# A first stage that makes 1536 value columns in order, and one modulation unit between the two streams' turns at each stage end

## The chip, the cores and the metric

One core of a Trainium2 chip. The metric is the device time in microseconds of one launch, the median over the runs. Everything is float32 at the interface; the products are made in float32 by splitting each operand into a rounded part ("hi") and the rest ("lo") and adding three products (hi·hi, hi·lo, lo·hi).

## The reference, cut to what matters

Two streams of 128 tokens (prompt and sample), D = 2048, go through two layers: neighbourhood attention with an MLP, then gated linear attention with an MLP. Each of the four sub-layers is modulated by a condition vector:

```python
m = silu(cond) @ w_ada + b_ada               # (6 * D) per layer: shift, scale, gate, twice
h = rmsnorm(x, g) * (1 + scale) + shift      # before each sub-layer
q, k, v = split(h @ w_qkv)                   # layer 0: 2048 -> 3 * 2048, 16 heads of 128
x = x + gate * rmsnorm(sublayer(h), g2)
```

The outputs are both streams, the prompt's new keys and values of layer 0, and the final states of layer 1. With 256 token rows the work is mostly reading 0.6 GB of weights once and multiplying by them.

## The kernel before, in words

**Units.** Weights come in slabs of 2048 x 256 (2 MB), each in two halves of 1 MB that SP loads into the two buffers of `RAW`. ACT rounds a half into `WHI` (`split_hi`, L1531), DVE subtracts it into `WLO` (`split_lo`, L1776) and so frees `RAW`; `WHI` and `WLO` have four slots. TensorE multiplies in one of three forms:

- `features_out` (L1232, L1233): the weights stand in the array and the tokens stream, 512 columns for hi and 256 for lo. Queries and keys are made so.
- `tokens_out` (L1241 to L1243): the tokens stand, and 256 weight columns stream, three times. The attention's values are made so.
- `out_half` (L1300 to L1302): the tokens stand, 512 weight columns stream, three times. A unit here is 512 rows x 512 columns, 24 matmuls, and two units do the work of one slab. All stages with a 2048-wide output are made so.

**Modulation units.** The 2 x 12288 columns of `w_ada` are 96 blocks of 256 columns. The first 16 blocks (layer 0's first shift and scale) are the first stage's. The other 80 are spread over the later stages, one "modulation unit" each (`ada_rows`, L1259): 32 small matmuls on 2 MB of weights in `ADW` into PSUM bank `ROWB`, a copy by ACT (`ada_row`) and two small stores by ACT's queue (`store_row`). Before each stage end the rows are fetched back, summed and transposed. SP loads a unit's 2 MB when the previous unit has been used.

**First stage (layer 0).** It runs in eight steps t (four groups j of 512 columns, scale then shift). A step needs four row tiles of 1 MB in four buffers `FIRST[v]` (`load_first`, L1101); a tile is loaded again as soon as TensorE has used it (`first_used`). TensorE's `first_rows` (L1414) uses a tile, ACT copies the row, `first_select` (L1424) turns it. When scale and shift of group j are there, ACT and DVE modulate that group of the tokens, split it into `HM` and raise `h_ready`. TensorE then runs `first_unit(j, u)` (L1438, L1439) with this group on 768 query columns, in six PSUM banks that stay open over all groups. At the very start TensorE waits for the tokens and their norm and turns them (`turn_first`, L1376) before the first row tile is used.

**Attention stage.** `ORDER` lists the remaining 21 slabs: K and V of pairs 0 to 2, then Q, K and V of pairs 3 to 7. A slab has four quarters (two halves, two banks). Between quarters TensorE runs one modulation unit (not in the last slab) and pieces of at most one head: turning its keys, scores, turned probabilities, outputs. Heads go with a V slab and the slab behind it (`HEAD_AT`); the last two heads go with the last slab. GpSimd stores new keys and values and loads the cached ones.

**Output stages and stage ends.** The output projections run as four slabs n of 512 columns. In the last slab the prompt half goes ahead of the sample half. At the stage end each stream gets its norm (`both_norms` on DVE, `finish_stage` on ACT), TensorE turns it quarter by quarter (`turn_stream`, L1376) into two PSUM banks per stream, ACT modulates the prompt's part and DVE the sample's (L1942), and the next stage's `HM` groups are made (L1686, L1960). `turn_rest` is what TensorE does from the prompt's third quarter on.

**Order.** Each engine has its own list of instructions and runs it in order; semaphores tie them. The order of the loads on SP is written out by hand.

Of the kernel before, what the change touches and what calls it, by code (L numbers as in the profile page):

```python
# [76 lines left out]
def build_program(nc, x_prompt, x_sample, cache_na_k, cache_na_v, state_gla, c, c_ctx, w_ada, b_ada, norm_g,  # L77
# [12 lines left out]
    with ctx:  # L90
# [72 lines left out]
        FB = 6  # L163
        FN = FB * P
        FU = 2 * FN
# [4 lines left out]
        M_REST = M_QKV0 + FB // 2  # L170
# [9 lines left out]
        A_WO0 = A_QKV0 + M_WO0 - M_REST - 1  # L180
        A_MLP0 = A_WO0 + NB
        GU = 2 * NB + 1
        A_QKV1 = A_MLP0 + HID_GROUPS * GU
        A_WO1 = A_QKV1 + 2 * NB
        A_MLP1 = A_WO1 + NB
        A_END = A_MLP1 + 2 * NB
# [48 lines left out]
        PROMPT_TB, SAMPLE_TB = [psum[4], psum[6]], [psum[5], psum[7]]  # L235
# [15 lines left out]
        PLAN_WO, PLAN_V = ((0,), (1,), (2, 3), ()), ((0, 1), (2, 3), (4, 5), (6, 7))  # L251
        PLAN_MLP = {GU: ((0,), (1,), (2, 3), (4,)), 2 * NB: ((0,), (1,), (2,), (3,))}

        def out_units(g, n, a, per):
# [4 lines left out]
        FLUSHES = [(A_QKV0, 32, A_WO0), (32, A_MLP0, A_MLP0), (A_MLP0, 64, 64), (64, 80, A_WO1), (80, A_MLP1, A_MLP1),  # L259
                   (A_MLP1, A_END, A_END)]  # L260
# [13 lines left out]

        def evacuated(m0, n, b):
# [8 lines left out]
        HEAD_AT = {SLAB_OF["V", h // 2] + h % 2: h for h in range(TAIL)}  # L284
# [7 lines left out]
        VR = [RING[:, 1024 + 512 * j:1536 + 512 * j].rearrange("p (s n) -> p s n", s=2) for j in range(2)]  # L292
        KCACHE = [RING[:, 2048 + DH * p:2048 + DH * p + DH] for p in range(2)]
# [15 lines left out]
        newv_out = [sem("newv_out0"), sem("newv_out1")]  # L309
        scores_done, negmax_ready, exp_done = sem("scores_done"), sem("negmax_ready"), sem("exp_done")  # L310
        probs_ready, probs_turned, probt_ready = sem("probs_ready"), sem("probs_turned"), sem("probt_ready")
        kcache_in = [sem("kcache_in0"), sem("kcache_in1")]
        vcache_in = [sem("vcache_in0"), sem("vcache_in1")]

# [3 lines left out]
        def attention_tensor(pe, unit, feature_body, token_body, ada_rows):  # L318
# [40 lines left out]
            def outputs(h):  # L359
                j, p = h // 2, h % 2  # L360
                pe.wait_ge(probt_ready, NA_H if h >= TAIL else h + 1)
                pe.wait_ge(bank_free, na_evacuated("V", j))
                pe.wait_ge(vcache_in[p], 16 * (j + 1))
                pe.wait_ge(o_copied, min(h, TAIL))
                o, v = OUT_B[h], VR[j % 2]
                d = slice(DH * p, DH * p + DH)
                mm(o[:, 0:TOK], v[:, 0, d], PROBT[h][:, 0:P], start=True, stop=True)
                mm(o[:, TOK:T2], v[:, 1, d], PROBT[h][:, P:2 * P], start=True, stop=False)
                return mm(o[:, TOK:T2], VCACHE[p], PROBT[h][:, 2 * P:3 * P], start=False, stop=True)

            def between(r):
                h, before = HEAD_AT.get(r), PROBS_AT.get(r)

                def point(q):
# [15 lines left out]
                    if r == LAST:  # L390
                        if q == 0:
                            keys(TAIL)
# [20 lines left out]
        def attention_scalar(act, split_hi, ada_row, store_row):  # L413
# [20 lines left out]
            def turned_probs(h):  # L434
# [3 lines left out]
                if h == NA_H - 1:  # L438
                    act.wait_ge(newv_out[0], 16 * (NA_H // 4))
                actv(PROBT[h], PROBT_B[h][:, 0:3 * P], ACT.Copy).then_inc(probt_ready, 1)  # L440

            def o_hi(q):
                act.wait_ge(o_copied, 4 * q + 4)
                actv(O_HI[:, 4 * q:4 * q + 4, :], OQ[:, 4 * q:4 * q + 4, :], ACT.Copy).then_inc(sem("o_hi"), 1)

            for r in range(SLABS):
# [4 lines left out]
                heads = (TAIL, TAIL + 1) if r == LAST else () if h is None else (h,)  # L451
                for x in heads:
# [4 lines left out]
                if r < LAST:  # L457
                    store_row(A_QKV0 + r)
# [10 lines left out]
        def attention_vector(dve, split_lo, evacuate, halves):  # L469
# [27 lines left out]
            def evacuate_slab(r):  # L497
                kind, j = ORDER[r]
                if kind == "V":
                    if j > 1:  # L500
                        dve.wait_ge(newv_out[j % 2], 16 * (j // 2))
# [29 lines left out]
        def attention_pool(pool):  # L531
# [7 lines left out]
            for h in range(2):  # L539
                load_key(h)  # L540
                load_value(h)
            for h in range(NA_H):
# [4 lines left out]
                if h % 2:  # L547
                    pool.wait_ge(newk_staged, h + 1)
                    pool.dma_start(new_na_k[0, 0, h - 1:h + 1].rearrange("h t d -> t h d"),
                                   NEWK.rearrange("p (h d) -> p h d", h=2)).then_inc(newk_out, 16)  # L550
                    pool.wait_ge(bank_free, na_evacuated("V", j))
# [505 lines left out]
        def _(sp):  # L1057
# [35 lines left out]
            def load_first(t):  # L1093
# [3 lines left out]
                for v in range(4):  # L1097
                    if t:
                        sp.wait_ge(first_used, 4 * (t - 1) + v + 1)
                    src = w_ada[0, 4 * P * v:4 * P * (v + 1), col:col + FC].rearrange("(c p) n -> p c n", p=P)  # L1100
                    sp.dma_start(FIRST[v], src).then_inc(first_in[v], 16)  # L1101

            def load_first_weights(j):

                m = j + 1
                for u in range(2):
                    sp.wait_ge(lo_done, m * 2 + u + 1)
                    row = FC * j + 2 * P * u
                    src = wq0[row:row + 2 * P, 0:FN].rearrange("(c p) n -> p c n", p=P)
                    sp.dma_start(RAW[:, u, 0:FU].rearrange("p (c n) -> p c n", c=2), src).then_inc(raw_in[u], 16)  # L1110

            sp.sem_inc(raw_in[0], 16)
            sp.sem_inc(raw_in[1], 16)
# [11 lines left out]
            for j in range(4):  # L1125
                load_first(2 * j)
                load_first_weights(j)
                load_first(2 * j + 1)
# [6 lines left out]
            for r in range(1, SLABS):  # L1135
                load_slab(M_REST + r, wq0, 0, na_column(*ORDER[r]))
                if r < LAST:
                    load_ada(A_QKV0 + r, 0, (A_QKV0 + r) * UC)
# [6 lines left out]

            for n in range(YN):
# [1010 lines left out]
```

## Time and profile before

| | |
|---|---|
| median of 3 runs | 2587.89 us (2587.22 to 2588.99) |
| profiled execution, time / span | 2585.63 / 2583.5 us |
| TensorE matmul busy | 2517.4 us (97%) |
| weight loads of TensorE busy | 2049.2 us (79%) |
| DVE busy | 1364.8 us (53%) |
| ACT busy | 1050.7 us (41%) |
| GpSimd busy | 116.5 us (5%) |
| granted TensorE clock, mean | 0.989 |
| read from memory | 623.90 MB, 245 GB/s over the span |

The times below are microseconds from the start of the span. A busy TensorE is not TensorE at its peak: matmuls overlap, so the step from one start to the next is what a matmul costs. A granted clock of 1.00 is 2.4 GHz and 0.50 is 1.2 GHz.

### The profile page before, as it was taken

To read this page: it belongs to the slowest core of one execution; us is meant where nothing else is said; L and a number is where in the kernel's file an instruction comes from. 1 tells how busy PE (TensorE), PEld (TensorE's weight loads), DVE (VectorE), ACT (ScalarE), POOL (GpSimd) and SP (SyncE) were. 2 spreads that over 40 slices of the span, in tenths; PEclk is the share of its full clock that TensorE was granted. 3 is DMA by queue.
4 is the path that set the end of the run, shared out by engine and by line. 5 is a ranking of instruction groups with operands and counts; after the bars stand their busy time and mean duration, and the time that the engine had idled before them with its cause. 6 is when DMAs were issued, how large, how long until landed. Compare 5 with 4: busy or idle time off the path is not lost.

```text
span 2583.5 us, 38232 instructions
## 1 busy us (share of the span) xinstructions
PE 2517.4 (97%) x15138; PEld 2049.2 (79%) x15138; DVE 1364.8 (53%) x1504; ACT 1050.7 (41%) x1150; POOL 116.5 (5%) x167
## 2 busy tenths in 40 slices
PE   6899999999999999999999999999999999999998
PEld 3488888778878878878777777897787888888887
DVE  1244445476536536535555454565765465564665
ACT  3234334363433423323443365484633343333342
POOL 0021000000000000000000022200000000000000
PEclk8899999999999999999999999999999999999999
DMA  8989998758878888887796954458588656555554
GB/s 323 378 275 289 301 291 288 275 184 267 283 264 266 277 270 260 271 276 252 263 317 220 315 176 167 143 196 295 180 261 289 213 179 214 163 195 195 183 197 174
DMA packets 499594, 634.58 MB, mean 246 GB/s; under 512 B 12209, under 2 KB 384737, under 8 KB 498209
## 3 DMA queue, kind: packets, MB, share of 16 engines
q1 hardware_dynamic: 490752, 608.46, 70.6%
q0 software_dynamic: 6400, 23.31, 2.6%
q8 instruction: 77, 1.26, 0.2%
q10 hardware_dynamic: 2336, 1.31, 0.2%
q14 instruction: 29, 0.23, 0.0%
HBM read 623.90 MB, written 9.13 MB: 245 GB/s over the span
## 4 chain that ended last, share of the span: by engine, by line
PE 85%; DMA 7%; DVE 4%; ACT 2%; issue 1%; POOL 0%; SPq 0%; ACTq 0%; DVEq 0%
PE PS L1232 22%; PE PS L1300 11%; PE PS L1301 11%; PE PS L1302 11%; PE PS L1233 11%; PE PS L1259 5%; PE PS L1241 2%; PE PS L1243 2%; PE PS L1242 2%; DVE WLO L1776 2%; DMA ADW<-in_w_ada 2%; DMA RAW<-in_w_o_na 2%; DMA RAW<-in_w_o_gla 2%; DMA RAW<-in_w_mlp 1%; ACT WHI L1531 1%; PE PS L1376 1%
## 5 line engine op out<-in xcount | busy, mean ns | idle before, releaser
L1776 DVE TENSOR_TENSOR WLO<-RAW,WHI 128x2048 fp32r<-128x2048 f32 (+1 forms) x386 | 875.5, 2282 | 728.3 <-ACT WHI L1531 727.7
L1531 ACT ACTIVATE WHI<-RAW 128x2048 fp32r<-128x2048 f32 (+1 forms) x386 | 730.3, 1904 | 671.1 <-DMA RAW<-in_w_mlp 458.1
L1232 PE MATMUL PS<-HM,WHI 128*128 128x512 f32 x2464 | 877.8, 401 | 3.0 <-DVE HM L1960 1.4
L1233 PE MATMUL PS<-HM,WLO 128*128 128x256 f32 x2464 | 691.8, 281 | 0.0
L1232 PEld LDWEIGHTS PS<-HM,WHI 128*128 128x128 f32 x2464 | 463.7, 188 | 128.4 <-issue 15.4
L1233 PEld LDWEIGHTS PS<-HM,WLO 128*128 128x128 f32 x2464 | 466.0, 189 | 0.2
L1300 PE MATMUL PS<-WHI,HID 128*128 128x512 f32 x1152 | 453.3, 394 | 2.8 <-DVE WLO L1776 2.8
L1301 PE MATMUL PS<-WLO,HID 128*128 128x512 f32 x1152 | 449.1, 390 | 0.0
L1302 PE MATMUL PS<-WHI,HID 128*128 128x512 f32 x1152 | 448.8, 390 | 0.0
L1300 PEld LDWEIGHTS PS<-WHI,HID 128*128 128x128 f32 x1152 | 216.3, 188 | 59.9 <-issue 15.7
L1302 PEld LDWEIGHTS PS<-WHI,HID 128*128 128x128 f32 x1152 | 216.4, 188 | 45.3
L1301 PEld LDWEIGHTS PS<-WLO,HID 128*128 128x128 f32 x1152 | 216.5, 188 | 43.0
L1557 ACT ACTIVATE HID<-CB 128x256 f32 x128 | 48.5, 418 | 377.0 <-DVE CB L2041 376.8
L1300 PE MATMUL PS<-WHI,HM 128*128 128x512 f32 x384 | 158.1, 412 | 0.3 <-DVE WLO L1776 0.3
L1259 PE MATMUL PS<-ADW,CS 128*32 128x256 f32 x2560 | 154.7, 382 | 0.2 <-issue 0.2
L1301 PE MATMUL PS<-WLO,HM 128*128 128x512 f32 x384 | 149.9, 390 | 0.0
L1302 PE MATMUL PS<-WHI,HM 128*128 128x512 f32 x384 | 149.9, 390 | 0.0
L1241 PE MATMUL PS<-WHI,HM 128*128 128x256 f32 x512 | 149.9, 293 | 0.0
L1243 PE MATMUL PS<-WHI,HM 128*128 128x256 f32 x512 | 145.1, 283 | 0.0
L1242 PE MATMUL PS<-WLO,HM 128*128 128x256 f32 x512 | 145.0, 283 | 0.0
L1801 DVE TENSOR_REDUCE CB<-PS 128x256 f32<-128x512 f32 x128 | 87.0, 689 | 106.3 <-PE PS L1233 106.2
L1259 PEld LDWEIGHTS PS<-ADW,CS 128*32 128x32 f32 x2560 | 75.4, 110 | 63.1 <-issue 20.4
(234 smaller groups left out, 1881.5 us busy)
## 6 DMA issues: line engine op xcount, KB each, us to landing
RAW<-in_w_mlp SPq DMA_DIRECT2D x256, 1024.0 KB, 5.8
ADW<-in_w_ada SPq DMA_DIRECT2D x176, 1024.0 KB, 8.7
RAW<-in_w_qkv_na SPq DMA_DIRECT2D x42, 1024.0 KB, 6.1
RAW<-in_w_qkvg_gla SPq DMA_DIRECT2D x32, 1024.0 KB, 6.5
SCR<-in_w_ada SPq DMA_DIRECT2D x16, 1024.0 KB, 11.5
RAW<-in_w_o_na SPq DMA_DIRECT2D x16, 1024.0 KB, 6.8
RAW<-in_w_qkvg_gla SPq DMA_DIRECT2D x32, 512.0 KB, 4.7
RAW<-in_w_o_gla SPq DMA_DIRECT2D x16, 1024.0 KB, 7.0
```

The costliest lines, as they stand in the source:

```text
L1232: mm(bank[:, 0:2 * T2], hi[:, k, cols], act[:, kc, 0:2 * T2], start=first, stop=False)
L1233: return mm(bank[:, 0:T2], lo[:, k, cols], act[:, kc, 0:T2], start=False, stop=last)
L1241: mm(bank[:, 0:UC], xh, hi[:, k, :], start=first, stop=False)
L1242: mm(bank[:, 0:UC], xh, lo[:, k, :], start=False, stop=False)
L1243: return mm(bank[:, 0:UC], xl, hi[:, k, :], start=False, stop=last)
L1259: end = mm(ROWB[32 * j:32 * j + 32, 0:UC], CS[:, UKC * u + k, :], w[:, k, :], start=(u == 0 and r == 0), stop=(u == 1 and r == 1))
L1300: mm(bank, xh, hi[:, k, :], start=(kc == 0), stop=False)
L1301: mm(bank, xh, lo[:, k, :], start=False, stop=False)
L1302: end = mm(bank, xl, hi[:, k, :], start=False, stop=(kc == KC - 1))
L1531: actv(WHI[:, 2 * s + u, 0:n], RAW[:, u, 0:n], ACT.Copy).then_inc(hi_done, 1)
L1776: tt(WLO[:, 2 * s + u, 0:n], RAW[:, u, 0:n], WHI[:, 2 * s + u, 0:n].bitcast(f32), ALU.subtract).then_inc(lo_done, 1)
L1801: return nc.vector.reduce_sum(dst, bank.rearrange("p (h t) -> p t h", h=2), AX.X)
```

## The change

- The first stage makes 1536 value columns (heads 0 to 11) in place of 768 query columns, in the `out_half` form: twelve units of 512 x 512 (three per group), in the same six banks. The matrix tiles of a group are loaded in an order written out between the row tiles; each waits until its `RAW` buffer is free. The result is copied to `FIRST_V` by six DVE copies, and three GpSimd stores take the place of six of the eight value stores.
- `turn_first` comes after the first four row tiles, not before them.
- `ORDER` has 18 slabs: Q and K of pairs 0 to 5, then Q, K and V of pairs 6 and 7. Every slab has a modulation unit, the last one too. Heads go with slabs 2 to 15, the last two with the last.
- Three of the modulation units go between the prompt's and the sample's turns of the first three stage ends (`BETWEEN`), into bank 1. Counts: attention stage 20 to 18, attention output 4 to 6, first MLP 36 as before, value stage of layer 1 8 to 6, its output 4 as before, second MLP 8 to 7, stage ends 0 to 3.
- The sample's turned quarters have four banks in place of two.

```diff
-        ORDER = [(x, j) for j in range(3) for x in "KV"] + [(x, j) for j in range(3, NA_H // 2) for x in "QKV"]
+        ORDER = [(x, j) for j in range(NA_H // 2) for x in ("QK" if 2 * j < FIRST_HEADS else "QKV")]
-        HEAD_AT = {SLAB_OF["V", h // 2] + h % 2: h for h in range(TAIL)}
+        HEAD_AT = {h + 2: h for h in range(TAIL)}
...
-        PROMPT_TB, SAMPLE_TB = [psum[4], psum[6]], [psum[5], psum[7]]
+        PROMPT_TB, SAMPLE_TB = [psum[4], psum[6]], [psum[5], psum[7], psum[2], psum[3]]
+        BETWEEN_ROWB = psum[1]
-        PLAN_WO, PLAN_V = ((0,), (1,), (2, 3), ()), ((0, 1), (2, 3), (4, 5), (6, 7))
+        PLAN_WO0, PLAN_WO, PLAN_V = ((0, 1), (2, 3), (4, 5), ()), ((0,), (1,), (2, 3), ()), ((0, 1), (2, 3), (4,), (5,))
...
+            first_weights = {(0, 3): (0, 1), (2, 1): (2,), (2, 3): (3,), (3, 2): (4,), (3, 3): (5,), (4, 1): (6,),
+                             (4, 3): (7,), (5, 2): (8,), (6, 0): (9,), (7, 3): (10, 11)}
+            for t in range(8):
+                for v in range(4):
+                    load_first(t, v)
+                    for q in first_weights.get((t, v), ()):
+                        load_first_weights(q)      # waits for lo_done of tile q - 2
...
+            def turn_rest(f, m0):
                 turn_stream(f, 0, range(2, 4))
+                pe.wait_ge(bank_free, evacuated(m0, YN - 2, 1))
+                ada_rows(BETWEEN[f - 1], BETWEEN_ROWB)
                 turn_stream(f, 1, range(4))
+                pe.wait_ge(row_ready, BETWEEN[f - 1] + 1)
...
+            def first_unit(q):
+                j, v, m, u = q // FV, q % FV, M_QKV0 + q // 2, q % 2
                 pe.wait_ge(lo_done, m * 2 + u + 3)
                 pe.wait_ge(h_ready, j + 1)
...
+                for b in range(2):
+                    for k in range(FG):            # three matmuls of 512 columns each, as in out_half
...
+            for v in range(4):
+                first_rows(0, v)
+            pe.wait_ge(sem("x_in"), 2 * 16)
+            turn_first()
+            FIRST_UNITS = {(0, 2): 0, (1, 0): 1, (1, 2): 2}
+            for t in range(1, 8):
                 for v in range(4):
                     first_rows(t, v)
-                    if v == 0 and t:
+                    if v == 0:
                         first_select(t - 1)
+                    if t > 1 and (t % 2, v) in FIRST_UNITS and (t, v) != (7, 2):
+                        first_unit(FV * (t // 2 - 1) + FIRST_UNITS[t % 2, v])
             first_select(7)
+            for q in range(FV * 3 - 1, FV * 4):    # units 8 to 11
+                first_unit(q)
...
                 if f < 3:                          # ACT, finish_stage, second stream
+                    ada_row(BETWEEN[f], False, BETWEEN_ROWB)
                     modulate(f + 1, shift, 2)
+                    store_row(BETWEEN[f])
                     modulated_hi(f + 1, 0)
```

## Rows read from the trace of the kernel before

**Rows 1.** The page's slices: what the DMA engines moved, in 40 equal parts.
```profile
GB/s 323 378 275 289 301 291 288 275 184 267 283 264 266 277 270 260 271 276 252 263 317 220 315 176 167 143 196 295 180 261 289 213 179 214 163 195 195 183 197 174
```
**Rows 2.** Stretches: length; TensorE, its loads, DVE, ACT, GpSimd; clock; DMA share, GB/s.
```profile
24.00:32.00 8.00, 7.17 (x69) 5.38 (x71) 2.08 (x3) 1.79 (x3) 0.00 (x0) 1.00 0.21 63
40.00:44.00 4.00, 2.44 (x15) 0.41 (x16) 1.60 (x1) 0.00 (x0) 0.00 (x0) 0.50 1.05 387
56.00:83.00 27.00, 22.73 (x132) 11.42 (x128) 6.44 (x11) 6.68 (x9) 0.00 (x0) 0.82 1.05 390
```
**Rows 3.** DMA answer, 32 to 125 us: the sum.
```profile
DMA packets 17860, 35.57 MB, mean 383 GB/s; under 512 B 560, under 2 KB 2011, under 8 KB 17855
```
**Rows 4.** Waits of SP's queue, 0 to 145 us (total, times, longest).
```profile
SPq L1101 <- PE PS L1414: 75.3, 28, 16.0
```
**Rows 5.** TensorE's timeline of the first stage (start, length, idle before).
```profile
18.68 9.82 PE L1376 MATMUL PS<-SCR,X 128*128 128x128 f32 x64 [12.72 <-DVE SCR L1974]
35.38 1.06 PE L1414 MATMUL PS<-ADW,CS 128*32 128x512 f32 x8 [2.41 <-DMA ADW<-in_w_ada]
38.08 1.93 PE L1414 MATMUL PS<-ADW,CS 128*32 128x512 f32 x8 [0.66 <-DMA ADW<-in_w_ada]
124.97 1.05 PE L1424 MATMUL PS<-BASE,CB 128*128 128x2 f32 x8 [0.72 <-ACT CB L1710]
130.45 0.76 PE L1438 MATMUL PS<-HM,WHI 128*128 128x512 f32 x1 [4.43 <-DVE HM L1960]
142.63 0.47 PE L1232 MATMUL PS<-HM,WHI 128*128 128x512 f32 x1 [0.88 <-DVE SCR L1801]
```
**Rows 6.** TensorE's timeline in the attention stage: a unit, a V quarter, a K quarter.
```profile
162.60 1.93 PE L1259 MATMUL PS<-ADW,CS 128*32 128x256 f32 x32
164.46 0.39 PE L1241 MATMUL PS<-WHI,HM 128*128 128x256 f32 x1
167.59 0.36 PE L1241 MATMUL PS<-WHI,HM 128*128 128x256 f32 x1
170.54 0.40 PE L1232 MATMUL PS<-HM,WHI 128*128 128x512 f32 x1
173.38 0.49 PE L356 MATMUL PS<-BASE,SCR 128*128 128x128 f32 x3
```
**Rows 7.** Stretches: an attention slab, the output stage, two units of layer 1's values.
```profile
193.09:208.66 15.57, 15.57 (x136) 13.79 (x139) 6.99 (x11) 5.84 (x10) 1.09 (x3) 1.00 0.88 280
446.00:545.00 99.00, 96.33 (x555) 77.02 (x554) 53.71 (x56) 44.23 (x67) 2.33 (x4) 1.00 0.79 274
1448.12:1461.08 12.96, 12.96 (x84) 9.87 (x88) 5.78 (x4) 4.10 (x3) 0.00 (x0) 1.00 0.99 339
```
**Rows 8.** TensorE's timeline, first output unit and the first stage end.
```profile
454.33 0.48 PE L1300 MATMUL PS<-WHI,HID 128*128 128x512 f32 x1
459.89 0.38 PE L367 MATMUL PS<-SCR 128*128 128x128 f32 x2
557.44 1.95 PE L1376 MATMUL PS<-SCR,X 128*128 128x128 f32 x16
562.47 4.67 PE L1376 MATMUL PS<-SCR,X 128*128 128x128 f32 x24 [3.09 <-DVE SCR L1872]
```
**Rows 9.** The other engines at the same stage end.
```profile
564.05 1.37 DVE L1942 TENSOR_SCALAR SCR<-PS,GAIN,MODT 128x128 f32<-128x128 f32 x4 [0.31 <-PE PS L1376]
565.51 1.06 ACT L1686 ACTIVATE HM<-SCR 128x1024 fp32r<-128x1024 f32 x1 [2.43 <-DVE SCR L1942]
575.44 1.90 ACT L1531 ACTIVATE WHI<-RAW 128x2048 fp32r<-128x2048 f32 x1
555.69 30.24 SPq L1063 DMA_DIRECT2D RAW<-in_w_mlp  x4
```
**Rows 10.** Groups by form: the two splits of a 1 MB tile (count, busy, mean ns).
```profile
L1776 DVE TENSOR_TENSOR WLO<-RAW,WHI 128x2048 fp32r<-128x2048 f32 x378 | 861.8, 2293 | 728.1 <-ACT WHI L1531 727.7
L1531 ACT ACTIVATE WHI<-RAW 128x2048 fp32r<-128x2048 f32 x378 | 718.8, 1913 | 671.1 <-DMA RAW<-in_w_mlp 458.1 <-DMA RAW<-in_w_qkvg_gla 71.4 <-DMA RAW<-in_w_o_na 41.9
```

More of the change, by code:

```diff
@@ L541, in attention_pool @@
                 load_value(h)
+            pool.wait_ge(bank_free, 4 + 2 * M_REST)
+            pool.wait_ge(first_out, 2)
+            for v in range(FV):
+                pool.dma_start(new_na_v[0, 0, 4 * v:4 * v + 4].rearrange("h t d -> t h d"),
+                               FIRST_V[:, v, 0, :].rearrange("p (h d) -> p h d", h=4)).then_inc(first_v_out, 16)
             for h in range(NA_H):
@@ L1144, in plan_ada, with with_between, mlp_group @@
                 return ada
+            def with_between(plan, n):
+                return plan[n] + ((max(map(max, filter(None, plan))) + 1,) if n == YN - 1 else ())
             for n in range(YN):
-                load_out(M_WO0, n, w_o_na[0], 0, range(4), plan_ada(PLAN_WO[n], A_WO0, 0))
-            def mlp_group(g, layer, m, a, per, layers):
+                load_out(M_WO0, n, w_o_na[0], 0, range(4), plan_ada(with_between(PLAN_WO0, n), A_WO0, 0))
+            def mlp_group(g, layer, m, a, per, layers, more=False):
                 def unit_ada(i, x, at):
@@ L1248, in ada_loads, with ada_rows @@
                 return a * 16 + (16 - A_QKV0 * 16)
-            def ada_rows(a):
+            def ada_rows(a, bank=ROWB):
                 pe.wait_ge(row_ready, a)
@@ L1258, in ada_rows @@
                             k = 4 * r + j
-                            end = mm(ROWB[32 * j:32 * j + 32, 0:UC], CS[:, UKC * u + k, :], w[:, k, :],
+                            end = mm(bank[32 * j:32 * j + 32, 0:UC], CS[:, UKC * u + k, :], w[:, k, :],
                                      start=(u == 0 and r == 0), stop=(u == 1 and r == 1))
@@ L1531, in split_hi, with ada_row @@
                     actv(WHI[:, 2 * s + u, 0:n], RAW[:, u, 0:n], ACT.Copy).then_inc(hi_done, 1)
-            def ada_row(a, first=False):
+            def ada_row(a, first=False, bank=ROWB):
                 act.wait_ge(ada_done, a + 2)
@@ L1536, in ada_row @@
                     act.wait_ge(row_out, rows_stored(a))
-                actv(MROW[:, :], ROWB[:, 0:UC], ACT.Copy).then_inc(row_ready, 1)
+                actv(MROW[:, :], bank[:, 0:UC], ACT.Copy).then_inc(row_ready, 1)
             def store_row(a):
@@ L1724, in mlp @@
                 first = 1 if last else 0
-                per = 2 * NB if last else GU
+                per = LU if last else GU
                 if last:
```

216 lines of the change are left out of this document (114 added, 102 removed).

## The prediction

> **What bounds the kernel now.** I read the page's slices first. DMA moves 323 and 378 GB/s in the first two slices of 65 us and mostly 160 to 300 later [rows 1], while TensorE is busy 97% of the span. So there are two regimes, and the stretches tell them apart. Up to about 125 us the DMA engines are the limit: share 1.05 at 387 to 390 GB/s, while TensorE is busy 22.73 of 27 us at a granted clock of 0.82, and at 0.50 earlier [rows 2]. From 32 to 125 us the rate is 383 GB/s with no hole [rows 3], and SP waits 75.3 us for TensorE to free a row buffer [rows 4]; that wait is harmless where other loads are in flight. There is one hole: 24 to 32 us, 63 GB/s [rows 2], because TensorE turns the tokens from 18.68 to 28.50 and only then uses the row tiles that have long landed [rows 5]. From 142.63 on TensorE is the limit: an attention slab of 15.57 us has 15.57 us of TensorE, with DVE at 6.99 and ACT at 5.84; the output stage has 96.33 of 99; two value units and a modulation unit have 12.96 of 12.96, with DMA at 339 GB/s [rows 7]. There, work that TensorE no longer does shortens the time by its own length, and work that moves into the first stage is paid in DMA bytes. Stage ends are a third regime: DVE and ACT make the norms and TensorE waits 3.09 us [rows 8].
>
> **The attention stage.** A V quarter takes 170.54 - 167.59 = 2.95 us, a K quarter 173.38 - 170.54 = 2.84 us; a Q quarter has the same form as K [rows 6]. Six V slabs go: 6 x 4 x 2.95 = 70.8. Three Q slabs come back: 3 x 4 x 2.84 = 34.1. Two of twenty modulation units go, each 164.46 - 162.60 = 1.86 us [rows 6]: 3.7. The head pieces stay, sixteen as before. The last slab now has a unit in bank `ROWB`, which the last head's scores reuse: TensorE waits for ACT's copy of it. The trace has no such wait; it costs 0 if the turned keys ahead of it cover it, and one more unit (1.86) if not. I take 0.4, nearer to nothing since a copy is short beside a unit. Sum: **-40.0 us**. Heads now come in every slab from 2 to 15; the slab of 15.57 us is one that has a head, behind another one with a head, and TensorE has no gap in it, so I add nothing for that.
>
> **The first stage: when does the attention stage begin?** Three counts.
>
> By DMA. Ahead of the last row tile, ten matrix tiles of 1.049 MB stand in place of eight of 0.786 MB: 4.19 MB more, at 383 GB/s [rows 3] 10.9 us. The hole closes, since the first four row tiles are now used as they land and their reloads go out: 8 us at 63 in place of 388 GB/s is 6.7 us regained. The last select ends 4.2 us later.
>
> By TensorE. One unit of 24 wide matmuls takes 459.89 - 454.33 = 5.56 us [rows 8]. From unit 0 to the last select stand 8 units (44.5), 21 row steps of 1.06 (22.3) and 6 selects of 1.05 (6.3), at the full clock [rows 5]: 73.1. ACT's copy between two steps, which I estimate at 0.7 us, adds 3.5 for five, and a cold start 1. Unit 0 can begin at about 51 (by the order of the loads, the hole closed), so the select ends near 128.6; before it ended at 126.02 [rows 5]. That is 2.6 us later. Both counts are nearly equal, and where two chains of equal length wait for each other the sum is above either: a row that has landed waits behind a unit, and its buffer's next load goes out later. I take 6.5.
>
> The tail. Before, from the last select (124.97) to the first slab (142.63) it was 17.7 us, 4.43 of it a wait for the last modulated group [rows 5]. Now unit 8 fills that wait and 9 to 11 follow: 1.05 + 4 x 5.56 + 0.9 = 24.2, so 6.5 later. Sum: **+13 us**; bounds +4 (only the DMA count, a shorter tail) and +39 (half clock, below). The chain ahead of the first slab (matrix tiles 10 and 11 split, then that slab's tile loaded and split: 1.91 + 2.29 a tile [rows 10], some 5 us a load) runs beside units 9 to 11 and ends a few us before them. `turn_first` now stands behind the first rows, not before: the later rows wait for it, but their loads are then already in flight.
>
> TensorE's array clock. The row shows a half-rate stretch: 0.50 at 40 to 44 us, with TensorE busy 2.44 of 4 us, and a row step of 1.93 us there beside 1.06 at the full rate [rows 2, 5]. The Trainium skill, "TensorE: Matmul & The Clock Gate", section "Loop structure matters more than you think", says that a loop which waits for a DMA ahead of each burst of matmuls lets the array fall to half rate. This trace agrees. I count on the full rate from unit 0 on, since units are twice as many; the other case is a rival. The same page, section "Back-to-back issue gap", gives about 131 ns for a sustained 512-column matmul; here it is 5.56 us / 24 = 232 ns [rows 8], so the trace disagrees, and by the page the tail would be 9.7 us shorter and the sum 2550.
>
> **The output stage of attention.** Two more modulation units: 2 x 1.86 = **+3.7 us**. Its slabs 0 to 2 then carry 8.4 MB in 4 units and 2 modulation units, the mix that layer 1's value stage shows without a TensorE gap at 339 GB/s [rows 7]. This stage has the squares on ACT as well, and has idled 2.7 of 99 us, so I add **+1** (0 to 4).
>
> **The units taken elsewhere.** Two fewer in layer 1's value stage and one fewer in the second MLP: 3 x 1.86 = **-5.6 us**, both stages bound by TensorE.
>
> **The units between the turns.** Prompt turns end at 559.39 and the sample's begin at 562.47 [rows 8]. A unit of 1.86 ends at 561.3, so its cost is **0**; three of them in the open would be +5.6. Behind it on TensorE stand the sample's turns, which wait for DVE until 562.4 anyway. ACT's copy and two store issues fall into its 2.43 us before L1686 [rows 9]. TensorE's new wait for the copied row stands ahead of the next MLP's first matmul, which waits for DVE's `HM` group much longer. On SP the load of the next modulation unit now waits for this one, to 561.3, and a matrix tile issued at 555.69 before stands behind it; ACT takes that tile at 575.44 [rows 9], 14 us later. The four banks for the sample and a warmer array (24 matmuls took 4.67 us) can give back only what DVE idles there, 0.31 us [rows 9] a stage end: 0 to -1 in all. DVE's six value copies replace six copies of the query banks; the three larger value stores lie on GpSimd, some 270 us ahead of anything that waits for them.
>
> **Sum.** +13 - 40.0 + 3.7 + 1 - 5.6 = -27.9 us. The profiled execution took 2585.6 us, 2.3 below the median of 2587.89, so 2557.7 against it and **2560.0 us** against the median.
>
> **Rivals.**
> - *Half clock in the first stage.* Sparse rows between units let the array fall: 21 rows x 0.87, 6 selects x 0.8, 8 cold starts x 0.9 make 30 us more in TensorE's chain, which then ends at 158.6, not 128.6; the shift is 32.6 + 6.5 = 39 in place of 13: **2586 us**. For it: 0.82 in 56 to 83 us [rows 2]. Against: the units' share doubles. Likely only in part, as one or two steps a group.
> - *The matrix tiles pace the rows: slower.* SP's list is in order, and each of ten tiles waits until the tile two before it is split; a row load stands behind that wait. Where nothing else is in flight, each costs a split of 1.91 + 2.29 = 4.2 us [rows 10], 42 us in all: -27.9 + 42 = +14, **2602 us**. It decides against the change from 2.8 us a tile on. Against: SP runs several loads ahead, and its long waits now cost no bandwidth [rows 3, 4].
> - *A head in every slab breaks the pace.* If the chain from keys through scores and probabilities is late by 1 us in each of 14 slabs: +14, **2574 us**. Against: 15.57 of 15.57 [rows 7].
> - *The stage ends and the output stage pay.* The three units in the open (5.6) and the output stage at its upper end (+3): **2569 us**.
> - *The change does less than it says:* the wide units bring nothing over V slabs because their loads are late and the attention stage starts 30 us later: 2577, a milder form of the first two.
>
> **Chances.** Forecast, within 2549 to 2571: 0.68. Half clock in full 0.07, in part or late loads (2571 to 2580) 0.09. Pacing, slower: 0.06. Heads 0.06. Stage ends 0.04. The range of 2546 to 2578 leaves out about 0.15. What a measurement can tell from no change is 0.2%, 5.2 us: faster means under 2582.7. Full half clock lies in the band about no change (2586), pacing above it. Faster 0.87, same 0.07, slower 0.06.
>
> **What would show it.** The first slab's matmul (142.63 now) near 155 and the first output unit (454.33 now) near 427: the attention stage 272 us long, not 312. No hole in DMA before 120 us. Granted clock near 1 from 60 us on. Stage ends with TensorE's unit inside the 3 us and `HM` times unchanged. Wrong if the first slab starts after 170, if attention slabs with heads take over 16 us, or if the stretches behind 430 us are not shifted alike.

## The result

The changed kernel takes 2575.71 us (median of 5 runs, 2574.60 to 2577.29) against 2587.89 (2585.75 to 2590.03, also five runs), a ratio of 0.995 with a 95% interval of 0.9939 to 0.9961. That is 12.2 us faster where 27.9 were forecast. It lies outside the range of 2549 to 2571 that was given a chance of 0.68, in the band of 2571 to 2580 that was given 0.09 (half clock in part, or late loads). The profiled execution's span is 2572.9 us, 10.6 shorter than before. Put on the same marks in both traces, the difference comes from these stretches:

| stretch, and the mark at its end | before | after | difference | forecast |
|---|---|---|---|---|
| first stage, to the last select | 124.97 | 136.45 | +11.5 | +6.5 |
| its tail, to the first attention slab | 142.63 | 162.90 | +8.8 | +6.5 |
| attention, to the first output unit | 454.33 | 436.36 | -38.2 | -40.0 |
| output of attention, to the sample's turn | 562.47 | 553.60 | +9.1 | +4.7 |
| first MLP, to the sample's turn | 1364.36 | 1355.38 | -0.1 | 0 |
| layer 1's values, to the output's last modulation unit | 1804.57 | 1791.34 | -4.2 | -3.7 |
| layer 1's output, to the sample's turn | 1841.62 | 1833.20 | +4.8 | 0 |
| second MLP, to the end of the span | 2583.5 | 2572.9 | -2.2 | -1.9 |

The columns "before" and "after" are starts on TensorE; the differences add up to -10.6. What gains came nearly as forecast (-44.7 in all, -45.6 said). What loses is the first stage and two output stages: 34.2 us in all, where 17.7 were said.

### The profile page after: what moved, and what is told of

It reads as the page before. It is cut to its first block, busy times and chain, and to the rows that moved or that the text cites. A ratio compares the mean times of both kernels' runs of the same rounds, so it can differ in the third digit from the quotient of the medians.

```text
span 2572.9 us, 37557 instructions
## 1 busy us (share of the span) xinstructions
PE 2508.4 (97%) x14850; PEld 2027.9 (79%) x14850; DVE 1366.2 (53%) x1496; ACT 1052.7 (41%) x1148; POOL 114.6 (4%) x164
## 4 chain that ended last, share of the span: by engine, by line
PE 80%; DMA 10%; DVE 5%; ACT 3%; issue 1%; SPq 0%; POOL 0%; ACTq 0%; DVEq 0%
PE PS L1256 23%; PE PS L1257 12%; PE PS L1324 10%; PE PS L1326 10%; PE PS L1325 10%; PE PS L1283 4%; DVE WLO L1816 3%; ACT WHI L1560 2%; DMA RAW<-in_w_qkvg_gla 2%; DMA RAW<-in_w_o_na 2%; DMA RAW<-in_w_mlp 2%; DMA RAW<-in_w_o_gla 2%; PE PS L1265 2%; PE PS L1267 1%; PE PS L1266 1%; DMA SCR<-in_w_ada 1%
## 5 line engine op out<-in xcount | busy, mean ns | idle before, releaser
L1816 DVE TENSOR_TENSOR WLO<-RAW,WHI 128x2048 fp32r<-128x2048 f32 x384 | 878.8, 2300 | 767.0 <-ACT WHI L1560 762.2
L1560 ACT ACTIVATE WHI<-RAW 128x2048 fp32r<-128x2048 f32 x384 | 731.7, 1915 | 729.7 <-DMA RAW<-in_w_mlp 484.8
L1256 PE MATMUL PS<-HM,WHI 128*128 128x512 f32 x2560 | 913.8, 401 | 7.3 <-DVE SCR L2053 3.5
L1257 PE MATMUL PS<-HM,WLO 128*128 128x256 f32 x2560 | 718.5, 281 | 0.0
L1256 PEld LDWEIGHTS PS<-HM,WHI 128*128 128x128 f32 x2560 | 482.2, 188 | 139.3 <-issue 18.4
L1257 PEld LDWEIGHTS PS<-HM,WLO 128*128 128x128 f32 x2560 | 484.6, 189 | 0.2
L1324 PE MATMUL PS<-WHI,HID 128*128 128x512 f32 x1152 | 453.9, 394 | 6.0 <-DVE WLO L1816 6.0
L1324 PEld LDWEIGHTS PS<-WHI,HID 128*128 128x128 f32 x1152 | 216.8, 188 | 63.6 <-issue 19.3
L1324 PE MATMUL PS<-WHI,HM 128*128 128x512 f32 x384 | 158.4, 413 | 5.0 <-DVE WLO L1816 3.5
L1283 PE MATMUL PS<-ADW,CS 128*32 128x256 f32 x2560 | 154.9, 382 | 0.7 <-DMA ADW<-in_w_ada 0.6
L1283 PEld LDWEIGHTS PS<-ADW,CS 128*32 128x32 f32 x2560 | 75.1, 109 | 63.5 <-issue 19.2
L1902 DVE TENSOR_TENSOR SCR<-PS,SCR 128x512 f32<-128x512 f32 x64 | 43.8, 690 | 108.4 <-PE PS L1326 108.2
L1324 PEld LDWEIGHTS PS<-WHI,HM 128*128 128x128 f32 x384 | 72.4, 188 | 29.0 <-issue 14.8
L1265 PE MATMUL PS<-WHI,HM 128*128 128x256 f32 x320 | 94.2, 294 | 0.0
```

The lines of the kernel that those rows point to most:

```text
L1256: mm(bank[:, 0:2 * T2], hi[:, k, cols], act[:, kc, 0:2 * T2], start=first, stop=False)
L1257: return mm(bank[:, 0:T2], lo[:, k, cols], act[:, kc, 0:T2], start=False, stop=last)
L1265: mm(bank[:, 0:UC], xh, hi[:, k, :], start=first, stop=False)
L1283: end = mm(bank[32 * j:32 * j + 32, 0:UC], CS[:, UKC * u + k, :], w[:, k, :], start=(u == 0 and r == 0), stop=(u == 1 and r == 1))
L1324: mm(bank, xh, hi[:, k, :], start=(kc == 0), stop=False)
L1560: actv(WHI[:, 2 * s + u, 0:n], RAW[:, u, 0:n], ACT.Copy).then_inc(hi_done, 1)
```

## The profile after

The page's slices of the changed kernel, to be held against [rows 1]: the first slice moves 361 GB/s in place of 323.

```profile
GB/s 361 360 271 287 291 287 285 348 174 277 294 252 272 281 243 279 278 259 264 265 300 266 251 179 159 166 169 334 179 260 288 183 187 205 166 193 197 184 196 175
```

The stretches of [rows 2], and three further ones (columns as there):

```profile
24.00:32.00 8.00, 8.00 (x60) 8.00 (x57) 2.08 (x3) 1.79 (x3) 0.00 (x0) 1.00 1.05 387
40.00:44.00 4.00, 2.34 (x16) 0.20 (x8) 1.18 (x1) 0.60 (x1) 0.00 (x0) 0.64 1.05 388
56.00:83.00 27.00, 23.51 (x135) 14.36 (x133) 8.66 (x11) 9.48 (x10) 0.00 (x0) 0.98 1.05 387
83.00:109.00 26.00, 24.95 (x119) 16.29 (x120) 8.61 (x7) 6.29 (x5) 0.00 (x0) 0.89 1.05 387
109.00:130.00 21.00, 16.79 (x103) 9.84 (x102) 4.92 (x10) 5.71 (x8) 0.00 (x0) 1.00 0.88 306
...
162.90:436.36 273.46, 273.23 (x2084) 230.77 (x2085) 137.04 (x189) 104.74 (x169) 24.03 (x41) 0.99 0.92 297
```

The hole at 24 to 32 us is closed, 387 GB/s where it was 63, and the clock at 56 to 83 us is 0.98 where it was 0.82: two points of the forecast that came true, the second in part: 83 to 109 us stays at 0.89, as it was before. But from 109 us on the DMA engines have pauses (share 0.88), so the bytes don't decide alone any more. SP's wait for row buffers (0 to 163 us here, 0 to 145 in [rows 4]) is a little shorter in sum, in shorter pieces, and waits for matrix tiles have come to it:

```profile
SPq L1118 <- PE PS L1437: 69.3, 26, 8.6
SPq L1081 <- DVE WLO L1816: 22.5, 3, 13.9
SPq L1126 <- DVE WLO L1816: 13.1, 6, 4.8
```

TensorE's timeline of the changed kernel (start, length, idle time before it and what ended it), to be held against [rows 5] and [rows 8]. L1437 is a row step, L1447 a select, L1462 to L1464 a unit of the first stage, L1256 the attention slabs, L1324 the output stage, L1283 a modulation unit, L1400 the turns:

```profile
83.24 1.93 PE L1437 MATMUL PS<-SCR,CS 128*32 128x512 f32 x8 [2.11 <-DMA SCR<-in_w_ada]
85.10 0.80 PE L1462 MATMUL PS<-WHI,HM 128*128 128x512 f32 x1
...
117.91 0.47 PE L1462 MATMUL PS<-WHI,HM 128*128 128x512 f32 x1 [2.59 <-DVE HM L2000]
125.40 1.07 PE L1437 MATMUL PS<-ADW,CS 128*32 128x512 f32 x8 [0.81 <-ACT CB L1741]
136.45 1.05 PE L1447 MATMUL PS<-BASE,CB 128*128 128x2 f32 x8 [0.72 <-ACT CB L1741]
162.90 0.47 PE L1256 MATMUL PS<-HM,WHI 128*128 128x512 f32 x1 [3.51 <-DVE SCR L2053]
164.65 0.63 PE L1256 MATMUL PS<-HM,WHI 128*128 128x512 f32 x1
...
527.47 0.77 PE L1324 MATMUL PS<-WHI,HID 128*128 128x512 f32 x1 [3.88 <-DVE WLO L1816]
544.04 1.95 PE L1400 MATMUL PS<-SCR,X 128*128 128x128 f32 x16
550.43 1.93 PE L1283 MATMUL PS<-ADW,CS 128*32 128x256 f32 x32
553.60 2.94 PE L1400 MATMUL PS<-SCR,X 128*128 128x128 f32 x24 [1.24 <-DVE SCR L1912]
```

Three waits stand out that the kernel before doesn't have: 2.59 us for the modulated group at 117.91, 3.51 ahead of the first attention slab, 3.88 in the last slab of the output stage (another of 3.53 us stands at 1807.90 in layer 1's output). Behind the 3.51 the matmuls take 0.63 us for a while, not 0.40. The unit at 550.43, in contrast, lies in the gap as forecast: from the prompt's first turn to the sample's it is 9.56 us in the kernel with it (544.04 to 553.60) and 9.55 in the one before (552.92 to 562.47).

What the waits wait for is on the other engines' timelines of the changed kernel:

```profile
144.72 2.57 SPq L1081 DMA_DIRECT2D RAW<-in_w_qkv_na  x2
155.39 4.62 POOL L2154 TENSOR_TENSOR CB<-CB,WINM 128x2048 f32<-128x2048 f32 x1 [8.39 <-DMA CB<-rpb_pad]
155.54 1.92 ACT L1560 ACTIVATE WHI<-RAW 128x2048 fp32r<-128x2048 f32 x1 [11.37 <-DMA RAW<-in_w_qkv_na]
157.49 4.66 DVE L1816 TENSOR_TENSOR WLO<-RAW,WHI 128x2048 fp32r<-128x2048 f32 x1 [10.60 <-ACT WHI L1560]
...
511.68 1.23 SPq L1089 DMA_DIRECT2D ADW<-in_w_ada  x2
516.06 2.98 SPq L1105 DMA_DIRECT2D RAW<-in_w_o_na  x2
514.40 1.92 ACT L1560 ACTIVATE WHI<-RAW 128x2048 fp32r<-128x2048 f32 x1 [0.70 <-DMA RAW<-in_w_o_na]
523.08 1.91 ACT L1560 ACTIVATE WHI<-RAW 128x2048 fp32r<-128x2048 f32 x1 [3.95 <-DMA RAW<-in_w_o_na]
```

At the first place the first slab's tile is issued at 144.72, is there at 155.5, and its split on DVE takes 4.66 us where such a split takes 2.29 [rows 10], while GpSimd adds the bias row beside it. In the kernel before the same addition ended just as the split began, so the two never met:

```profile
148.00 4.60 POOL L2100 TENSOR_TENSOR CB<-CB,WINM 128x2048 f32<-128x2048 f32 x1 [5.78 <-DMA CB<-rpb_pad]
152.58 4.49 DVE L1776 TENSOR_TENSOR WLO<-RAW,WHI 128x2048 fp32r<-128x2048 f32 x2 [7.10 <-ACT WHI L1531]
```

At the second place SP issues the 2 MB of the unit between the turns (511.68) ahead of the last slab's third tile (516.06); ACT gets that tile at 523.08, 8.68 us behind the one before it and 7.02 us behind its issue.

## The experiments

Theory T1: the first stage is late because TensorE's own chain (units, row steps, copies between them) and the loads are nearly equal and wait for each other, its tail for one late tile that DVE then splits beside GpSimd's addition, and the output stages for a modulation unit's load that stands ahead of a tile. The rival T2 in each case is the traffic: so many bytes more, whatever the order.

### The unit's load behind the last tile

```diff
-                    if q < len(plan):
+                    if q < len(plan) and plan[q] is not None:
...
-                return plan[n] + ((max(map(max, filter(None, plan))) + 1,) if n == YN - 1 else ())
+                last = (max(map(max, filter(None, plan))) + 1,)
+                return plan[n] + (() if n < YN - 1 else last if plan[n] else (None,) + last)
```

> Changed kernel with one edit: at the attention output and at layer 1's output SP issues the 2 MB load of the modulation unit that runs between the turns behind the last matrix tile of the stage, not ahead of one. T1 (in the changed kernel this load delays a matrix tile of the last output slab, and TensorE waits for that tile's split, 3.88 us at 527.47 and 3.53 us at 1807.90): both waits fall to about 1 and 0.3 us, the prompt's first turn comes near 540 in place of 544.04, the stage behind layer 1's output gains another 4 us, total about -8 us against the changed kernel, near 2568. T2 (the stage is late because slabs 0 to 2 hold two units each and load more, whatever the order at the end): the first turn moves by 2 us at most, nothing at layer 1's output, total within 2 us of 2575.7.

Measured: 2570.15 us (2566.52 to 2572.75), ratio to before 0.9924 (0.9907 to 0.994). Against the changed kernel's 0.995 the intervals overlap by a hair, so the stages decide. SP, ACT and TensorE in the last output slab:

```profile
515.21 2.97 SPq L1105 DMA_DIRECT2D RAW<-in_w_o_na  x2
518.22 1.13 SPq L1089 DMA_DIRECT2D ADW<-in_w_ada  x2
520.30 1.92 ACT L1561 ACTIVATE WHI<-RAW 128x2048 fp32r<-128x2048 f32 x1 [2.04 <-DMA RAW<-in_w_o_na]
524.69 0.64 PE L1325 MATMUL PS<-WHI,HID 128*128 128x512 f32 x1 [1.94 <-DVE WLO L1817]
```

The third and fourth tile now go ahead of the unit's load, the third is split 6.77 us behind the second (513.53, not shown) in place of 8.68, and the wait falls from 3.88 to 1.94. The issue of the third tile itself was not held up by the load ahead of it: in both kernels SP issues it as soon as DVE has freed its buffer (DVE's split ends at 516.03 and 515.18, not shown; issues at 516.06 and 515.21). The difference is the time to land, 7.02 us with the unit's 2 MB in flight and 5.09 without. From the first output unit to the sample's turn the stretch is 114.31 us (435.66 to 549.97), 117.24 in the changed kernel, 108.14 before. So the order of the load is 2.9 of the 4.4 us that my forecast of this stage was short of. In layer 1's output the same stretch goes from 41.86 to 39.51 (37.05 before). T1 holds at both places, for 2.9 and 2.4 us, not for the 4 I expected. In the six kernels here that keep this load where it was (the changed one and the five with one edit in or behind the first stage), the two stretches are 116.3 to 117.6 and 41.7 to 43.5 us long, so both differences are clear of that scatter.

### No units between the turns

```diff
-        PLAN_WO0, PLAN_WO, PLAN_V = ((0, 1), (2, 3), (4, 5), ()), ((0,), (1,), (2, 3), ()), ((0, 1), (2, 3), (4,), (5,))
-        PLAN_MLP = {GU: ((0,), (1,), (2, 3), (4,)), LU: ((0,), (1,), (2,), ())}
+        PLAN_WO0, PLAN_WO, PLAN_V = ((0, 1), (2, 3), (4, 5), ()), ((0,), (1,), (2, 3), ()), ((0, 1), (2, 3), (4, 5), (6, 7))
+        PLAN_MLP = {GU: ((0,), (1,), (2, 3), (4,)), LU: ((0,), (1,), (2,), (3,))}
...
-                ada_rows(BETWEEN[f - 1], BETWEEN_ROWB)
...
-                    ada_row(BETWEEN[f], False, BETWEEN_ROWB)
...
-                    store_row(BETWEEN[f])
```

> Changed kernel without the three modulation units between the turns: they go to the last slab of layer 1's value stage (two) and of the second MLP (one), as in the kernel before. T1 (their loads ahead of a matrix tile cost the output stages some 4 us each): attention output costs only its two units, the prompt's first turn near 540 in place of 544.04, layer 1's output gains 4, three units of 1.86 us come back in the open (+5.6): total about -2.5, near 2573. T2 (the output stage is late for its two further units per slab): turn stays near 544, layer 1's output stays 4 late, only the +5.6 shows: near 2581. My prediction's own pricing (units between the turns cost nothing, nothing else depends on them) gives 2581 too.

Measured: 2579.52 us (2573.05 to 2581.05), ratio 0.9954 (0.9938 to 0.9971). The total is nearer to T2 and to my own pricing; the stage that the two theories differ on is nearer to T1. TensorE in the last output slab and at the stage end:

```profile
526.93 0.47 PE L1324 MATMUL PS<-WHI,HID 128*128 128x512 f32 x1 [1.86 <-DVE WLO L1811]
552.21 6.62 PE L1400 MATMUL PS<-SCR,X 128*128 128x128 f32 x32 [3.09 <-DVE SCR L1907]
```

The wait is 1.86, as it was with the load merely put later (1.94), and the output stage 114.20 us long (438.01 to 552.21), as there (114.31). So the unit itself costs nothing in the gap, and its load's place costs 3 us: both readings agree. Layer 1's output is 38.71 us long (1797.98 to 1836.69), 3.2 less than in the changed kernel; without any unit between the turns it is still 1.7 longer than before. The total is not lower because the stretch up to layer 1's output (1354.42 to 1797.98) takes 443.56 us, 3.4 more than in the kernel before with the same twelve units in it, with TensorE waits of 1.56 and 0.64 us near 1500 that it doesn't have. Why these came is open.

### The tokens' turn ahead of the first rows again

```diff
-            for v in range(4):
-                first_rows(0, v)
             pe.wait_ge(sem("x_in"), 2 * 16)
             turn_first()
             pe.wait_ge(prompt_xn, 4)
             pe.wait_ge(sample_xn, 4)
+            for v in range(4):
+                first_rows(0, v)
```

> Changed kernel with the tokens' turn put back ahead of the first four row tiles. If that order made the hole in the loads at 24 to 32 us: the hole returns (about 63 GB/s for 8 us), the first unit starts some 5 us later than 52.5, and by the count of bytes everything behind is up to 6.7 us later: last select near 143, first attention slab near 169. Rival (TensorE's own chain of units and row steps decides the first stage, with slack ahead of it): the slab starts within 2 us of 162.9.

Measured: 2585.89 us (one run). TensorE:

```profile
18.57 9.83 PE L1400 MATMUL PS<-SCR,X 128*128 128x128 f32 x64 [12.68 <-DVE SCR L2014]
142.15 1.05 PE L1447 MATMUL PS<-BASE,CB 128*128 128x2 f32 x8 [0.72 <-ACT CB L1741]
169.21 0.77 PE L1256 MATMUL PS<-HM,WHI 128*128 128x512 f32 x1 [4.10 <-DVE SCR L2053]
```

The hole is back, but not as deep as before, since two matrix tiles are now loaded ahead of it (columns as in [rows 2]):

```profile
24.00:32.00 8.00, 7.17 (x68) 5.33 (x70) 2.08 (x3) 1.76 (x3) 0.00 (x0) 1.00 0.44 141
```

At 141 GB/s in place of 387 it holds 5.1 us by its bytes. The last select is 5.7 us later, the slab 6.3. So this part of the change is worth 6 us, near the 6.7 that I counted; the rival (slack in front of TensorE's chain) falls.

### Shorter units in the first stage

```diff
-                        mm(bank, xh, lo[:, k, :], start=False, stop=False)
```

> Changed kernel in which the twelve units of the first stage leave out one of their three products (hi of the tokens by lo of the weights), 16 matmuls in place of 24; that part of the values is left out. T1 (from about 60 us on TensorE's chain of units, row steps and copies decides when the last select comes): 7 units ahead of it save about 1.85 us each, so it starts 8 to 11 us earlier than 136.45, floored near 127 by the bytes; the four units behind save 7.4 more, unless the first slab's tile is late. T2 (the loads decide): the last select starts at most 3 us earlier.

Measured: 2571.34 us (one run). TensorE:

```profile
74.78 1.93 PE L1437 MATMUL PS<-ADW,CS 128*32 128x512 f32 x8 [3.66 <-DMA ADW<-in_w_ada]
110.27 1.94 PE L1437 MATMUL PS<-ADW,CS 128*32 128x512 f32 x8 [3.02 <-DMA ADW<-in_w_ada]
131.42 1.05 PE L1447 MATMUL PS<-BASE,CB 128*128 128x2 f32 x8 [0.72 <-ACT CB L1740]
157.48 0.76 PE L1256 MATMUL PS<-HM,WHI 128*128 128x512 f32 x1 [9.44 <-DVE SCR L2052]
```

Some 15 us of matmuls are gone ahead of the last select (eight units stand there, not the seven of the expectation, and each loses 1.85), and it comes 5.0 us earlier: between T1's 8 and T2's 3. TensorE now waits 3.66 and 3.02 us for rows at places where it didn't before, and from 50 us to the last select the DMA share is 1.04 at 379 GB/s, where it was 0.99 at 358 in the changed kernel. So the loads alone put the last select at about 131.4, and in the changed kernel TensorE's chain puts 5 us on top of them. Of the 7.4 us that the four units of the tail save, 0.4 shows: the slab's wait grows from 3.51 to 9.44, which shows that the tile's chain, not the units, opens the attention stage.

### GpSimd's addition behind the splits

```diff
+            pool.wait_ge(lo_done, M_REST * 2 + 4)
             nc.gpsimd.tensor_tensor(BIAS, BIAS,
```

> Changed kernel with GpSimd's addition of the bias row (4.62 us, 155.39 to 160.0) put behind DVE's splits of the first attention slab. T1 (DVE's split of that slab's first tile takes 4.66 us in place of 2.29 because it lies beside this addition): the split takes 2.3 us, the value copies behind it end 2.3 us earlier, the first slab's matmul starts 2 to 2.5 us before 162.9 (after a wait of about 1.2 in place of 3.51). T2 (the split is slow for the transfers that land at the same time): still above 4 us, slab unchanged.

Measured: 2573.97 us (one run). DVE, GpSimd and TensorE:

```profile
157.61 2.29 DVE L1816 TENSOR_TENSOR WLO<-RAW,WHI 128x2048 fp32r<-128x2048 f32 x1 [10.80 <-ACT WHI L1560]
163.48 4.60 POOL L2155 TENSOR_TENSOR CB<-CB,WINM 128x2048 f32<-128x2048 f32 x1 [16.60 <-DVE WLO L1816]
160.65 0.47 PE L1256 MATMUL PS<-HM,WHI 128*128 128x512 f32 x1 [1.30 <-DVE SCR L2053]
```

With the same load landing at the same time the split takes 2.29 us and the slab starts 2.25 us earlier: T1, in full.

### Tiles 10 and 11 ahead of the last row

```diff
-                             (4, 3): (7,), (5, 2): (8,), (6, 0): (9,), (7, 3): (10, 11)}
+                             (4, 3): (7,), (5, 2): (8,), (6, 0): (9,), (7, 2): (10, 11)}
...
-            first_splits = {0: (0, 1), 2: (4, 5), 4: (7, 8), 6: (9,)}
-            late_splits = {0: (2, 3), 1: (6,), 3: (10, 11)}
+            first_splits = {0: (0, 1), 2: (4, 5), 4: (7, 8), 6: (10,)}
+            late_splits = {0: (2, 3), 1: (6,), 2: (9,), 3: (11,)}
```

DVE's list of splits is changed like this one of ACT's.

> Changed kernel in which matrix tiles 10 and 11 are loaded ahead of the last row tile, and split one step earlier, so that the first attention slab's tile can be loaded some 10 us earlier than 144.72. If the wait of 3.51 us ahead of that slab is this late load: the wait goes to nothing, the slab starts right behind the units at 159.4 and its first matmuls take 0.40 us, not 0.63, in all -3.5 to -5.5 by the slab's second quarter. Price: the last row tile comes later, the last select moves by 0 to +4. Rival (TensorE's row chain has no slack, the two tiles' 2 MB stand ahead of it): the last select moves by 5 us and eats the gain.

Measured: 2570.21 us (one run). SP, DVE and TensorE:

```profile
132.73 12.56 SPq L1081 DMA_DIRECT2D RAW<-in_w_qkv_na  x2
157.57 4.66 DVE L1816 TENSOR_TENSOR WLO<-RAW,WHI 128x2048 fp32r<-128x2048 f32 x1 [7.49 <-ACT WHI L1560]
159.48 0.39 PE L1256 MATMUL PS<-HM,WHI 128*128 128x512 f32 x1
```

The slab's first tile is issued 12 us earlier, the wait is gone, the last select moves by 0.2 (136.68). The slab starts 3.4 us earlier, and the attention stage behind it (to 431.53) is 272.05 us long, 1.4 less, since its first matmuls run at 0.39. The split beside GpSimd still takes 4.66, of the second tile now, and no longer matters.

### Units one row later

```diff
-            FIRST_UNITS = {(0, 2): 0, (1, 0): 1, (1, 2): 2}
+            FIRST_UNITS = {(0, 3): 0, (1, 1): 1, (1, 3): 2}
```

> Changed kernel in which TensorE's first-stage units stand one row later (behind rows 3, 1 and 3 of the steps, not 2, 0 and 2), so that a unit lies where ACT copies a step's row (five gaps of 0.81, one of 0.72) and where TensorE waited 2.59 us for the modulated group. T1 (these waits, not the bytes, make the last select later than my count): it starts 4 to 6 us before 136.45, near the 131.4 that the shortened units reached, and the first slab 0 to 5 us before 162.9 (its late tile then takes over). T2 (the loads are what decides; rows simply land later): the last select moves by 1 us at most.

Measured: 2569.9 us (one run). TensorE:

```profile
85.92 1.94 PE L1437 MATMUL PS<-SCR,CS 128*32 128x512 f32 x8 [1.71 <-DMA SCR<-in_w_ada]
...
117.75 0.47 PE L1462 MATMUL PS<-WHI,HM 128*128 128x512 f32 x1 [1.19 <-DVE HM L2000]
...
134.65 1.05 PE L1447 MATMUL PS<-BASE,CB 128*128 128x2 f32 x8 [0.72 <-ACT CB L1741]
```

The five waits of 0.81 are gone and the one of 2.59 is 1.19, some 5.5 us together, but the last select moves by 1.8 only: a new wait for a row (1.71 at 85.92) and a first unit that begins at 55.1, not 52.5, took most of it. The slab comes at 161.14, behind a wait of 3.53. Neither T1 (4 to 6) nor T2 (1 at most), and nearer to T2 than it looks: in kernels here with no edit ahead of the last select it starts at 135.25 to 136.45, so that 1.2 of the 1.8 can be scatter. TensorE's waits are mostly slack that the loads take back.

### All together

> Changed kernel with three edits together: the load of the unit between the turns behind the last matrix tile (measured alone: -2.9 at the attention output, 2.3 at layer 1's), matrix tiles 10 and 11 ahead of the last row tile, and the bias addition behind the first slab's splits. If the three waits are independent: first slab near 159.4, attention output 104.8 long in place of 107.7, -5 in front and -5.5 behind: 2565 (2561 to 2570). If what is gained in front is lost again before the attention output: 2570.

Measured: 2562.75 us (2561.17 to 2564.04), ratio to before 0.9887 (0.9871 to 0.9904). The output stage (to the sample's turn) of the kernel before, of the changed one and of this one, columns as in [rows 2]:

```profile
454.33:562.47 108.14, 102.38 (x563) 80.74 (x562) 62.29 (x84) 54.59 (x88) 2.33 (x4) 1.00 0.75 257
```

```profile
436.36:553.60 117.24, 111.16 (x659) 85.06 (x657) 62.20 (x84) 55.54 (x90) 2.38 (x4) 0.97 0.77 265
```

```profile
158.12:430.16 272.04, 271.81 (x2085) 229.46 (x2084) 134.89 (x188) 104.79 (x169) 31.24 (x46) 1.00 0.92 300
...
430.16:544.06 113.90, 109.21 (x659) 83.21 (x657) 62.30 (x84) 55.33 (x90) 2.37 (x4) 1.00 0.80 273
```

The slab starts at 158.12, 4.8 us earlier; attention takes 272.04; the output stage 113.90. Of the 8.8 us by which TensorE was busier in the changed kernel's output stage than before, 2 were matmuls at half clock behind the wait: they are gone here at a clock of 1.00 (109.21 in place of 111.16). Behind a wait of the same length the clock fell in the kernel with the later load alone, so half of these 2 us is not the edits' own (last section). Layer 1's output is 39.80. The three waits are independent, as expected; of the 4.8 us in front, 1.1 lies ahead of the last select (135.31), which is within its scatter.

> The three edits together (2562.75) and the units one row later. T1: the last select near 131, the first slab 4 to 5 us before 158.1, total 2558 (2556 to 2561). T2: within 2 us of 2562.75.

Measured: 2562.3 us (2561.65 to 2562.87), ratio 0.9895 (0.9878 to 0.9911): T2. The last select comes 1 us earlier and the slab at 157.18, which is all that the units' place gives with the other three edits in.

## Why the prediction was wrong

**Right.** TensorE bounds the attention stage, and the count of quarters that go and come holds: 311.70 us before, 273.46 after, 272.04 once the slab in front of it is not late; that is -39.7 where I had -40.0. Heads in every slab don't break the pace: modulation units start at 227.92 and 243.24, 15.3 us apart, and TensorE is busy 273.23 of 273.46 us. The units taken out of layer 1's values and the second MLP gave 4.2 and 2.2, where 3.7 and 1.9 were said. The unit between the turns is hidden in its gap. The hole in the loads closed, worth 6 us. Half clock in the first stage did not come in full: 0.98 in 56 to 83 us, 0.89 in 83 to 109. Of the three signs of being wrong, the third came: the stretches behind 430 us are not shifted alike (+9.1 and +4.8 in two of them, -0.1 in the MLP between).

**Wrong: the first stage, +20.3 for +13.** My two counts, 4.2 us by the bytes and 2.6 by TensorE, were not far off, and I said that two equal chains end above either. The term that failed is the allowance for that: I took 6.5, and it was 11.5. Shortened units leave 131.4, with the loads at their full rate, within 2.3 us of my count of bytes (124.97 + 4.2 = 129.2). TensorE's count is short: from the first unit (52.45, where I had 51) to the end of the select (137.50) it is 85.1 us, and I had counted 77.6. Four items that I left out add up to 7.4 of these 7.5: the wait for the modulated group (2.59), the row that came late (2.11), its step at half clock (1.93 for 1.06), and the unit behind it, which began at half clock too (7.5 us to the next row step, where the unit at 63.01 takes 5.6; the sum had one such start, and the first unit used it up).

The wait for the group is ACT's and DVE's work on it, and my rows showed its length: 4.43 us behind the last select [rows 5]. It is 4.45 here, from the end of a select at 113.46 to the unit at 117.91, and only two row steps stand in between. The other three items are what the two chains do to each other: the late row's buffer was freed at 70.57, behind the unit that began at 63.01, its load was issued at 71.55 and landed 11.7 us later among others, TensorE idled, and the clock was 0.89 in 83 to 109 us. This is read from the trace; no experiment takes these waits out one by one, and moving the units hides some of them and brings back others. A sum for such a pair needs a term for each hand-over (each place where one chain waits for the other), not one allowance.

In the tail I wrote that the chain ahead of the first slab "runs beside units 9 to 11 and ends a few us before them". It ended 3.5 us behind them. I priced the split at 2.29 and the load at some 5 us; the load took 10.8 (a second tile and a modulation unit's 2 MB were issued behind it while it was in flight), and the split 4.66. Loading the tile 12 us earlier takes the wait of 3.51 away in full; moving the addition takes 2.2 of it.

**Wrong: the output stages.** For attention's I had +4.7 with bounds of 3.7 to 7.7; it was 9.1. And layer 1's I had not on the list: +4.8. The failing step is that of the units between the turns: I looked at the gap where the unit is computed, and at the tile that stands behind the *next* unit's load, but not at what is loaded beside this unit's own 2 MB: the third tile of a slab whose prompt half uses a tile each 2.8 us. Two experiments agree that its price is 2.9 or 3.0 us in attention's output and 2.4 or 3.2 in layer 1's. What is left over is 1.5 above the forecast's 4.7 in the one, inside its bounds. In the other it is 2.5 us with the later load and 1.7 with no unit between the turns at all: waits for tiles are seen there (1.09 and 0.49 us with the later load, 1.20 and 0.52 without the units, 0.32 before), and with the later load another 0.7 behind the prompt's first turn (10.24 us to the sample's, 9.55 before). Why these tiles come late stays open.

With the three edits together the kernel takes 2562.75: 25.1 us below the median that the forecast started from, and 27.4 below that of the kernel before as measured beside it (2590.14). Between the profiled spans it is 21.2 (2583.5 to 2562.3), where the change alone had 10.6 and 27.9 were said: more than half of what was missing is three waits that were not in the sum. What no edit here takes away is the rest of the first stage, whose last select is still 10.3 us later than before (6.5 said), and 2.8 us of layer 1's output (0 said).

## What to carry to other kernels

Price a moved unit of work at two places: where it is computed and where it is loaded, and ask there which tile is in flight beside it and how soon that one is needed (here 2 MB made a 1 MB tile land in 7.0 us and not 5.1). Where two chains come out equal, look for the hand-overs between them (each wait of one engine that the other's order makes, each restart at half clock behind it) and sum those, since shortening one of the two gave back a third of its own cut here (15 us of matmuls gave 5). When a stage is moved in time, look at what runs beside its critical steps on engines that nobody counts.

## What the hardware showed

DVE's split (two inputs in SBUF) took 4.66 us beside GpSimd's addition and 2.29 without it, at the same place and with the same load. It ended at 162.15, 2.1 us behind GpSimd's end at 160.01, nearly the whole of the 2.29 us that it takes alone: so it had hardly advanced until then. DVE's copies out of PSUM were not slowed: four took 2.48 us beside the moved addition (163.21 to 165.69) and 2.47 without it. The Trainium skill, "SBUF — State Buffer", section "SBUF: two separate sides", says that GpSimd and DVE share one pair of ports as an exclusive lock, which a DVE operation with two SBUF inputs needs too against a GpSimd operation that reads SBUF, and that the one that comes second blocks until the other ends. The two splits and the copies here agree with it.

A wait does not always cost the same behind it. After 3.88 us of waiting the granted clock was 0.50 for the next 4 us, and a matmul took 0.63; after 1.94 us, in the kernel with the later load, 0.55 in the next 3.8 us; after 1.89 us at the same place, in the kernel with the three edits, the clock stayed at 1.00. So a wait of 2 us cost either its own length or about 1 us more (TensorE busy 110.25 us in the stage, 109.21 with the clock at 1.00). The same is seen ahead of the first attention slab, in the changed kernel behind 3.51 us of waiting and in the one with the units one row later behind 3.53 (columns as in [rows 2]):

```profile
162.90:166.90 4.00, 4.00 (x15) 3.48 (x16) 4.00 (x5) 0.00 (x0) 0.13 (x1) 0.64 1.08 336
```

```profile
161.14:165.14 4.00, 4.00 (x23) 3.49 (x24) 4.00 (x5) 0.00 (x0) 0.12 (x1) 1.00 1.09 333
```

The attention stage behind it was 273.46 us long in the first and 272.13 in the second. What decides between the two no run here shows, so differences of 1 to 2 us between single runs can be the clock's.
